# Staged gate weights of a mixture of experts, issued by GpSimd behind its own copy

## The edit

`load_part` issues on the engine that is given instead of always on SyncE. The staged gate(e+1) goes out of SyncE's loop, which is now up(e), down(e) for all 31 experts that it loads. GpSimd issues it instead: behind the copy of a half it waits for that copy's end, and issues the load of the next expert's half into the place in `ring` from which it has just copied. The first and the last expert of GpSimd's loop are written out, since the staged gate(1) still comes from SyncE and nothing is staged behind expert 31. Loads of GpSimd count in semaphores of their own, `early`. How much is loaded, in what pieces, into what places, and what TensorE waits for stay the same.

```diff
-        self.nc.sync.dma_start(to, source.rearrange("o (p k) n -> p (o k) n", p=P)).then_inc(landed, 16)
+        sp.dma_start(to, source.rearrange("o (p k) n -> p (o k) n", p=P)).then_inc(landed, 16)
...
-            with sp.Fori(1, E - 1) as e:
-                load(e, 1)
-                for q in range(PARTS):
-                    sp.wait_ge(weights.home[q], e + 1)
-                    weights.stage_gate(sp, bass.ds(e + 1, 1), q)
-                load(e, 2)
-            for m in (1, 2):
-                load(E - 1, m)
+            with sp.Fori(1, E) as e:
+                for m in (1, 2):
+                    load(e, m)
...
-            with pool.Fori(1, E) as e:
+            def bring_home(q, staged, loads, last):
+                pool.wait_ge(staged[q], 16 * loads)
+                pool.wait_ge(used[q], last)
+                pool.sem_inc(room[q], 1)
+                weights.bring_home(pool, q).then_inc(weights.home[q], 1)
+
+            def stage_next(e, q):
+                pool.wait_ge(weights.home[q], e)
+                weights.stage_gate(pool, slice(e, e + 1) if isinstance(e, int) else bass.ds(e, 1), q, early)
+
+            early = [sem(f"gate_early{q}") for q in range(PARTS)]
+            last = ended(pool, 0)
+            for q in range(PARTS):
+                bring_home(q, weights.staged, 1, last)
+                stage_next(2, q)
+            with pool.Fori(2, E - 1) as e:
                 last = ended(pool, e - 1)
                 for q in range(PARTS):
-                    pool.wait_ge(weights.staged[q], 16 * e)
-                    pool.wait_ge(used[q], last)
-                    pool.sem_inc(room[q], 1)
-                    weights.bring_home(pool, q).then_inc(weights.home[q], 1)
+                    bring_home(q, early, e - 1, last)
+                    stage_next(e + 1, q)
+            last = ended(pool, E - 2)
+            for q in range(PARTS):
+                bring_home(q, early, E - 2, last)
```

More of the change, by code:

```diff
@@ L1567, in load, with stage_gate @@
             self.load_part(sp, which, m, q, self.raw[p][:], self.landed[p])
-    def stage_gate(self, sp, which, q):
+    def stage_gate(self, sp, which, q, staged=None):
         to = self.ring[:, q, :].rearrange("p (k n) -> p k n", n=D)
-        self.load_part(sp, which, 0, q, to, self.staged[q])
+        self.load_part(sp, which, 0, q, to, (staged or self.staged)[q])
     def bring_home(self, pool, q):
```

## The program it belongs to

```python
logits = h @ w_router + b_router
top_logit, top_idx = lax.top_k(logits, 4)          # four experts for each token
gates = softmax(top_logit)
def expert_block(xb, e):                           # the tokens of expert e
    g = minimum(xb @ w_gate[e] + b_gate[e], 7.0)
    u = clip(xb @ w_up[e] + b_up[e], -7.0, 7.0)
    act = g * sigmoid(1.702 * g) * (u + 1)
    return act @ w_down[e] + b_down[e]
# each token: the sum of its four experts' rows, weighted with its gates
```

## Where the time went without the edit

| | |
|---|---|
| median of 3 runs | 2574.47 us (2572.79 to 2574.59) |
| profiled execution | 2570.1 us, of which the span of the core is 2568.4 us |
| PE busy | 2474.7 us, 96% of the span |
| DVE, ACT, POOL busy | 1241.5, 369.8, 274.3 us |
| DMA queue q1 (SyncE) | 651.31 MB |
| DMA queue q0 (GpSimd) | 76.09 MB |
| HBM read | 726.31 MB, 283 GB/s over the span |

### Profiler output for the unedited kernel

How to read it: one execution, slowest core, us unless ns; L and a number is a source line. 1 busy time by engine, 2 the same in 40 slices (tenths; PEclk the granted TensorE clock), 3 DMA queues, 4 the chain that set the end, 5 groups by cost and what they waited for, 6 DMA issues and landing times. The chain is left out here.

```text
span 2568.4 us, 34526 instructions
## 1 busy us (share of the span) xinstructions
PE 2474.7 (96%) x13181; PEld 1542.5 (60%) x13182; DVE 1241.5 (48%) x2368; ACT 369.8 (14%) x759; POOL 274.3 (11%) x128
## 2 busy tenths in 40 slices
PE   7999999999999999999999999999999999999998
PEld 3654333333333333337888877868876995676984
DVE  2733322233222223324483268657996666354566
ACT  2322111111111111111113110011001100132000
POOL 0002222222222222210000000000100000000000
PEclk9999999999999999999999999999999999999999
DMA  9548999999997999997445269844997553324551
GB/s 366 221 182 325 426 428 428 427 428 428 427 428 324 428 428 428 427 421 283 176 146 202 84 226 339 313 154 162 378 383 258 203 168 127 138 78 144 164 196 49
DMA packets 191134, 728.36 MB, mean 284 GB/s; under 512 B 9808, under 2 KB 103342, under 8 KB 163286
## 3 DMA queue, kind: packets, MB, share of 16 engines
q1 hardware_dynamic: 171432, 651.31, 64.6%
q0 software_dynamic: 19632, 76.09, 7.5%
HBM read 726.31 MB, written 1.05 MB: 283 GB/s over the span
## 5 line engine op out<-in xcount | busy, mean ns | idle before, releaser
L1679 PE MATMUL bank<-first_raw,experts_xs 128*64 128x512 f32 x2112 | 473.1, 595 | 1.7 <-issue 1.7
L1574 POOL COPY first_raw<-ring 128x4096 f32<-128x4096 f32 x62 | 229.2, 3698 | 889.1 <-DMA ring<-in_w_gate 640.9
L1679 PEld LDWEIGHTS bank<-first_raw,experts_xs 128*64 128x64 f32 x2112 | 146.1, 137 | 295.7 <-issue 285.9
L1679 PE MATMUL bank<-first_raw,tiled_act_s 128*64 128x512 f32 x1056 | 250.5, 619 | 37.6 <-DMA first_raw<-in_w_down 35.4
L1997 PE MATMUL bank<-hT,ring 128*128 128x256 f32 x1024 | 223.2, 380 | 2.8 <-DMA ring<-in_w_in 1.4
L1832 DVE COPY tiled_spread<-bank 128x256 f32<-128x256 f32 x33 | 14.0, 424 | 419.7 <-PE bank L1712 419.7
L1997 PEld LDWEIGHTS bank<-hT,ring 128*128 128x128 f32 x1024 | 194.0, 190 | 31.3 <-issue 5.2
L1679 PEld LDWEIGHTS bank<-first_raw,tiled_act_s 128*64 128x64 f32 x1056 | 76.7, 142 | 203.6 <-issue 147.9
L2469 PEld LDWEIGHTS bank<-hT,big 128*128 128x128 f32 x1408 | 162.1, 192 | 11.6 <-issue 11.6
L2469 PE MATMUL bank<-hT,big 128*128 128x128 f32 x1408 | 164.7, 275 | 2.1 <-DVE hT L477 2.1
L2594 PE MATMUL bank<-big,ffn_actT 128*128 128x512 f32 x352 | 154.7, 592 | 0.0
(11 more groups left out here) (513 smaller groups left out, 3051.8 us busy)
## 6 DMA issues: line engine op xcount, KB each, us to landing
first_raw<-in_w_up SPq DMA_DIRECT2D x64, 2048.0 KB, 22.0
first_raw<-in_w_down SPq DMA_DIRECT2D x64, 2048.0 KB, 23.7
ring<-in_w_gate SPq DMA_DIRECT2D x62, 2048.0 KB, 25.2
big<-in_ffn_w_gu SPq DMA_DIRECT2D x88, 1024.0 KB, 7.7
ring<-in_mod_w POOLq DMA_DIRECT2D x30, 2048.0 KB, 10.7
big<-in_ffn_w_down SPq DMA_DIRECT2D x44, 1024.0 KB, 5.0
ring<-in_w_in SPq DMA_DIRECT2D x16, 2048.0 KB, 8.2
first_raw<-in_w_mod SPq DMA_DIRECT2D x19, 1024.0 KB, 5.4
```

The costliest lines, as they stand in the source:

```text
L1574: return self.nc.gpsimd.tensor_copy(self.raw[q].rearrange("p k n -> p (k n)"), self.ring[:, q, :])
L1679: last = nc.tensor.matmul(bank[b][h * HALF:(h + 1) * HALF, :], stationary(kt), raw[p][:, k, h * C:(h + 1) * C], start=kt == 0, stop=kt == ...
```

## On the chip

Run time stayed within half a per cent, up by 0.16%.

The changed kernel takes 2580.48 us (median of 16 runs, 2575.35 to 2584.42), the kernel before 2574.99 us beside it (16 runs, 2570.9 to 2578.68). The ratio to it is 1.0016, with a 95% interval of 1.0010 to 1.0023: 4.1 us slower, 2.6 to 5.9. The forecast was 3.6 us slower.

What follows compares the result with a forecast made beforehand. Transfers were taken to bound the experts' stretch (428 GB/s), with two pauses. -1.3 us for order and pauses plus 0.5 x 9.8 for turns gave +3.6 us, 2578 us; own range 2575.5 to 2581, 8 in 10 2568.5 to 2585.

Steps and rivals of the forecast that it cites:

- Issue: 60 gate loads issued by GpSimd, 0.77 us each, hidden in its idle time; no cost, and the transfer rate stays.
- Pauses: Transfers stop at 224 to 228 and 820 to 832 us; filling both alone gains 4.2 + 9.8 - 3.9 = 10.1 us.
- the second pause: 820 to 832 us, at the one expert with two items; two gate loads fill 9.8 us, 3.9 us go back behind it.
- the ledger for f = 1.2: Sum if queues take turns at once: 5.0 us later at the second pause, 8.0 us slower at the end.
- f: Loads of gate(e+2) moved before the second half of up(e) lands; bounds 0 and 2, 0.5 taken.
- Order: Gate(e+1) ahead of up(e), served as issued, moves TensorE's wait from down to up; -1.3 us with the pauses filled.
- the next two waits: TensorE's waits for down's first half ahead of the second pause, 0.66 + 2.31 us, fall away: 0.9 us earlier at its end.
- the ledger: Step-by-step sum for loads served as issued: last wait ends at 1113.0 us, products at 1123.4; -1.3 us (-3.0 to +0.4).
- Turns: Engines serving both queues in turn let more gate bytes go too early; 0.5 x 9.8 us was added.
- a newcomer's wait: Delay of a load joining full queues, behind the other queue's packets; 4 us estimated, 9 us if counted in packets.
- the rival of turns at once: Queues alternate at once, over 0.8 loads go too early, TensorE waits at up; 6.3 to 8.0 us slower, 2581.5; chance 0.2.
- the price of a load: Cost at the end of each further gate load that goes too early: up to 9.8 us.

Runs made afterwards that it cites:

- the run where no gate passes u1: Changed kernel with one wait more: from expert 2, GpSimd issues gate(e+2) only once the second half of up(e) has landed; 0.9991 of before, -2.3 us.
- the kernel that does this alone: Kernel before, one queue, but gate(e+1) goes ahead of up(e) for the first expert and the one behind the two-item expert; 0.9973, -7.0 us.

## Review

### Why the prediction came out near

**Issue** was right: 60 issues of 0.53 to 0.69 us on GpSimd are hidden, and in the run where no gate passes u1 the new queue costs nothing that shows.

**Pauses** had the right mechanism and, by the DMA shares, too large a size: 10.1 us forecast, 7.0 (3.9 to 10.3) measured in the kernel that does this alone. The term that was too small is what goes back, 3.9 us behind the second pause where 5.6 were empty, and none behind the first where 2.4 were. In the changed kernel nothing is left of the second pause's 9.8 us, since TensorE comes to its end 7.2 us late (839.77 against 832.62); the ledger for f = 1.2 had 5.0 there.

**Order** was near in its sum, -1.3 us against -2.3 (-5.4 to +0.5), and wrong in one step, that the next two waits fall away and TensorE gets to the end of the pause 0.9 us earlier. The waits at d0 do fall away. But in the kernel where no gate passes u1 (f = 0) one more wait at u1 comes before the pause, at 806.86 us, 29.4 us behind the one at 777.49, while TensorE's own pace is 26.88 us: 2.5 us later that the ledger didn't count. So SyncE's up loads behind the pause go out at 834.15 us, 1.5 us later than before instead of 0.9 earlier, and the last wait, u1 of expert 30, ends at 1115.80 us where the ledger had 1113.0. The experts' last product starts 0.2 us earlier than before in that trace (1151.36 against 1151.57), where the ledger without a lowered clock at the end gives 3.0. The runs' interval holds both. In the changed kernel itself that extra wait does not come: behind 782.84 us the next up product, at 809.05, waits for nothing.

**Turns** is the term that was mis-sized. The prediction took f = 0.5, from a newcomer's wait between 4 and 9 us. Measured, the gate's first bytes come 3.7 us behind the issue in the full stretch, and 1.2 to 1.4 us in an empty one (827.51 to 828.7, 223.45 to 224.8 us), so the newcomer's own wait is 2.3 to 2.5 us, about four packets of 0.61 us. Behind packets of 16 KB (a load of GpSimd's) it was no longer than behind 4 KB (a load of SyncE's), where 2.5 us was read: neither a count of packets nor the growth with size that was put into the estimate. With 2.4 us the prediction's formula gives f = 1.0 (11.8 less 2.4, over 9.8); the rest of the measured 1.2 is u1 landing later, 23.0 us into its item (926.95 to 949.96) where 21 was put. So f is what the rival of turns at once had. That rival also named the mark, TensorE waiting at u1 for some 3 us at a time; 4.13 and 2.91 us are shown above. Its price, 6.3 to 8.0 us, fits the traces, where d0 of expert 30 ends 6.9 us later, but lies above the runs' interval of 2.6 to 5.9. So the forecast of +3.6 came near the measured +4.1 by luck, because f was too small and the price of a load too large: 0.5 x 9.8 = 4.9 us stood for what the runs put at 6.4, which is 5.3 us for each of 1.2 loads (1.7 to 9.4 by the ends of the two intervals). The 9.8 was an upper bound: the prediction's own two ledgers, -1.3 us at f = 0 and 8.0 at f = 1.2, give 7.7 for a load.

The Trainium skill, "DMA: Bandwidth & Descriptors", section "Queues, rings and completion order", has an engine drain some 9 to 17 descriptors of one queue before it turns to the next. If a descriptor is a packet of the profile, this trace does not agree: here the run is about one. GpSimd's first 16 packets, one for each engine, go from 938.7 to 939.3 us, and from 939.3 to 940 us 14 of SyncE's large packets go beside 5 of GpSimd's.

The marks that were named came: bytes from 225 us, the hole behind the first up loads (0.59 over 850 to 856 us is 2.5 us, forecast some 4), u1 in the place of d0, no wait for GpSimd's copy, 428 GB/s. One came in another place: the pause's transfers begin at 828 us, not 820, because TensorE reaches it later by what it lost at u1, and by a lowered clock besides (6.42 us for 3.65 at 782.84).

The two profiled executions differ by 3.2 us more behind this stage (10.1 less 6.9), where the change touches nothing. Most of that is the clock. From 1269 to 1277 us the changed kernel has a granted clock of 0.57:

```profile
1269.00:1277.00 8.00, 8.00 (x26) 5.52 (x26) 3.47 (x8) 4.63 (x5) 0.00 (x0) 0.57 0.70 239
```

At the same products the kernel before has 1.00 (1262 to 1270 us), and there the same two rows of products lie 2.5 us closer together (1259.91 and 1265.20 us, against 1267.01 and 1274.77).

Open is why the price of a load is smaller in the runs than in the ledger. The clock is a candidate: in one kernel the product behind a wait of 2.3 us takes 5.35 or 3.65 us, so the end of the stage can move by 1.7 us with it. And of the 35 runs of the kernel before that were taken beside the first experiments, the fastest, 2570.55 us, has a mean granted clock of 0.992, the slowest, 2584.38 us, of 0.987. No run separates this.

### What to carry to other kernels

Where transfers bound a stage, one queue in the order of need is worth keeping: here a second queue with packets of the same size took half of the engines from 3.7 us behind its issue on, however late its load was wanted. Look for the stretches where the queue stands empty and reorder there alone, then look at the stretch behind, since what went early is missing there. A second queue did no harm that shows once its loads were held back until the transfer that must not be passed had landed.

### What the runs showed of the hardware

- In the changed kernel the first bytes of a gate came 3.7 to 3.8 us behind GpSimd's issue where the other queue kept the engines full, 1.2 to 1.4 us where they were empty.
- Two queues with packets of 16 KB share packet for packet, 79 to 78; with packets of 4 KB against 16 KB the small ones got 28% of the bytes, more than the fifth of strict turns.
- A third of the bytes in packets of 4 KB took the bound stretch from 428 to 416 GB/s.
- TensorE's granted clock went with how its idle time was cut, not with how much there was. The kernel where no gate passes u1, with 42 waits of at most 1.3 us and 46.0 us in all, keeps its upper level (2.4 GHz) from 300 to 700 us:

```profile
300.00:700.00 400.00, 374.23 (x1742) 134.76 (x1740) 86.87 (x252) 47.54 (x84) 112.09 (x55) 1.00 1.01 428
```

The changed kernel waits less, 39.6 us in 15 waits of up to 4.4 us, and has 0.96 there: behind some single long waits the next product runs in part at the lower level (1.2 GHz), as the 6.42 us for 3.65 and a granted clock of 0.60 behind 782.84 show. Behind others it does not: 2.86 us ahead of 949.96, and 3.65 us for the product.
